# A hybrid layer with expert retrieval: the second tile's diagonal and state products, gate and norm behind the first head's retrieval

## What was changed

In `front_steps(0)` the first tile's turns, B/C and off products go ahead of `y_n` and the last `z`; the second tile's `b_diag`, `b_state`, `z_gate` and `b_n` leave the front. In `first_tile()` they come behind the first head's retrieval and `g_exp(0)`, with two output parts of the second tile behind them; `b_n` stands between the third and fourth step of the second head's retrieval; the second tile's `y_t` follows it, and the order of the remaining output parts and query parts changes. The copies of the second tile's `y_t` "b" are ScalarE's now. So that both tiles' scan inputs can stand at once, the first tile's lie in three places of the u ring, and the second tile's where the convolved x was (`18432 + 4096` on). Two kept blocks get places among the keys and values of later tiles and are loaded early.

```diff
@@ front_steps
-        out += bias + c[:2] + z[:1] + [step for steps in beside for step in steps] + [("y_n", g)] + z[3:] + mixed
-        out += first[1:4] + second[:1] + first[4:6] + o[:1] + first[6:] + [("z_silu", g)] + gates[:1]
-        out += second[1:4] + [("b_n", 0, 1)] + second[4:6] + o[1:2] + second[6:] + gates[1:] + [("b_n", 1, 1)]
+        out += bias + c[:2] + z[:1] + [step for steps in beside for step in steps] + first[1:5] + [("y_n", g)] + first[5:6] + z[3:] + mixed
+        out += first[6:] + [("z_silu", g)] + second[:1] + gates[:1] + second[1:4] + [("b_n", 0, 1)] + o[:1] + second[4:6] + o[1:2]
@@ first_tile
-    out = first[:1] + turned_norm(0)[1:] + [("n2", 0, 1)] + [("y_t", "b", 1, half) for half in range(2)]
-    out += first[1:] + [("un", 0)] + first_keys + own_o(1, (1, 0)) + tops[0] + [("g_exp", 0)] + tops[1] + [("g_norm", 0)]
-    out += own_o(1, (1, 1), (0, 2)) + second[:1] + own_o(1, (0, 3)) + second[1:]
+    scan = scan_steps(1)[6:]
+    out = first[:1] + turned_norm(0)[1:] + [("n2", 0, 1)] + first[1:] + [("un", 0)] + first_keys + tops[0] + [("g_exp", 0)]
+    out += scan + [("z_gate", 1)] + own_o(1, (1, 0), (1, 1)) + tops[1][:3] + [("b_n", 1, 1)] + tops[1][3:] + [("g_norm", 0)]
+    out += [("y_t", "b", 1, half) for half in range(2)] + second[:1] + own_o(1, (0, 2)) + second[1:] + own_o(1, (0, 3))
@@ by_scalar
-def by_scalar(kind, t):
+def by_scalar(kind, t, which=None):
-    return t < LAST if kind == "g_t" else t >= (1 if kind == "n2_t" else GT)
+    return t < LAST if kind == "g_t" else t >= (1 if kind == "n2_t" or which == "b" else GT)
@@ Trunk
+        self.xdt_second = cut(18432 + 4096, 1024)
+        self.xend_second = cut(18432 + 5120, 1024)
-        homes = [self.scores[:, 1]] + [self.v_ring[:, at:at + 2, :] for at in (6, 0, 2, 4)]
-        self.kept_block = {u: pieces(home) for u, home in zip(KEPT_BLOCKS, homes)}
+        self.kept_block = {u: pieces(home) for u, home in zip(KEPT_BLOCKS, (self.scores[:, 1], self.v_ring[:, 6:8, :], self.v_ring[:, 0:2, :]))}
+        self.kept_block[KEPT_BLOCKS[3]] = self.kT_c[:, :, GT:, :].rearrange("p a t n -> p a (t n)")
+        self.kept_block[KEPT_BLOCKS[4]] = self.v_c[:, GT:, :]
+    def xdt_of(self, t):
+        return (self.u_ring[:, 0, :], self.xdt_second)[t] if t < GT else self.xdt
+    def xend_of(self, t):
+        return (self.u_ring[:, 1, :], self.xend_second)[t] if t < GT else self.xend
+    def junk_of(self, g):
+        return self.junk if g else self.u_ring[:, 3, :512]
+    def y_b_of(self, t):
+        return self.y_b[:, t % GT, :] if t else self.u_ring[:, 2, :]
@@ sync_program
-        elif step == ("b_diag", 1, 1):
-            filled(step)
+        elif step == ("x", 0, 9):
             load_kept(U_O + 7)
-        elif step == ("b_n", 1, 1):
-            sp.wait_ge(k.bn_full, 2)
+        elif step == ("x", 0, 11):
             load_kept(U_Q + 1)
...
```

More of the change, by code:

```diff
@@ L528, in plan_banks @@
             t = at[1] if kind == "y_t" else at[0]
-            plan.take(step, pool, 1, 4 if kind in ("n1_t", "y_t", "n2_t", "g_t") and by_scalar(kind, t) else singles[kind])
+            plan.take(step, pool, 1, 4 if kind in ("n1_t", "y_t", "n2_t", "g_t") and by_scalar(kind, t, at[0] if kind == "y_t" else None) else singles[kind])
         if n < BEHIND:
@@ L1278, in y_n @@
         for i, part in enumerate(parts):
-            chain.link(act_fn(k.junk, part, ACT.Square, accum_out=k.ms[:, 2 + i:3 + i]))
+            chain.link(act_fn(k.junk_of(g), part, ACT.Square, accum_out=k.ms[:, 2 + i:3 + i]))
         root(k.ms[:, 2:6], 512).then_inc(k.yn_root, 1)
@@ L1539, in scalar_program @@
             n1_t(*at)
-        elif kind == "y_t" and by_scalar("y_t", at[1]):
+        elif kind == "y_t" and by_scalar("y_t", at[1], at[0]):
             y_t(*at)
@@ L1746, in b_turn @@
         cols = slice(c * B_HALF, (c + 1) * B_HALF)
-        tt(heads(k.xdt[:, cols]), heads(ps), of_heads(k.dt, t, c), ALU.mult).then_inc(copied_, 1)
+        tt(heads(k.xdt_of(t)[:, cols]), heads(ps), of_heads(k.dt, t, c), ALU.mult).then_inc(copied_, 1)
         if t < GT:
-            tt(heads(k.y_b[:, t % GT, cols]), heads(ps), spread_heads(k.rows[:, 2, c * 8:c * 8 + 8], 8), ALU.mult).then_inc(copied_, 1)
+            tt(heads(k.y_b_of(t)[:, cols]), heads(ps), spread_heads(k.rows[:, 2, c * 8:c * 8 + 8], 8), ALU.mult).then_inc(copied_, 1)
     def b_cb(t):
@@ L1761, in b_off @@
         if t < GT:
-            tt(heads(k.xend[:, cols]), heads(ps), of_heads(k.from_start, t, c), ALU.mult).then_inc(copied_, 1)
+            tt(heads(k.xend_of(t)[:, cols]), heads(ps), of_heads(k.from_start, t, c), ALU.mult).then_inc(copied_, 1)
         tt(heads(k.state[:, cols]), heads(k.state[:, cols]), of_heads(k.whole, t, c), ALU.mult).then_inc(k.state_full, 1)
@@ L1770, in b_off @@
         copied(("b_turn", t, c))
[L1771 to L1772 removed]
+        y = k.y_b_of(t)[:, cols]
+        tt(y, y, k.xend_of(t)[:, cols], ALU.add).then_inc(k.off_added, 1)
         dve.wait_ge(k.off_added, o + 1)
[L1774 removed]
+        tt(heads(k.xend_of(t)[:, cols]), heads(k.xdt_of(t)[:, cols]), of_heads(k.to_end, t, c), ALU.mult).then_inc(k.xend_full, 1)
     def b_diag(t, c):
         _, ps, copied_ = filled(("b_diag", t, c))
[L1778 removed]
+        y = k.y_b_of(t)[:, c * B_HALF:(c + 1) * B_HALF]
         tt(y, ps, y, ALU.add).then_inc(copied_, 1)
@@ L2175, in y_t @@
             pe.wait_ge(k.bn_full, t + 1)
-            src = k.y_b[:, t % GT, half * 512:(half + 1) * 512]
+            src = k.y_b_of(t)[:, half * 512:(half + 1) * 512]
         else:
@@ L2284, in b_diag @@
             hd = c * 8 + j
-            last = mm(ps[:, j * HD:(j + 1) * HD], k.seg_of(t)[:, hd, :], k.xdt[:, hd * HD:(hd + 1) * HD], start=True, stop=True)
+            last = mm(ps[:, j * HD:(j + 1) * HD], k.seg_of(t)[:, hd, :], k.xdt_of(t)[:, hd * HD:(hd + 1) * HD], start=True, stop=True)
         last.then_inc(filled, 1)
@@ L2291, in b_state @@
         ps, filled = open_(("b_state", t, c))
-        mm(ps, k.bnat[:, c * P:(c + 1) * P], k.xend[:, half_of_b(c)], start=True, stop=True).then_inc(filled, 1)
+        mm(ps, k.bnat[:, c * P:(c + 1) * P], k.xend_of(t)[:, half_of_b(c)], start=True, stop=True).then_inc(filled, 1)
     def z(t, u):
```

16 lines of the change are left out of this document (6 added, 10 removed).

## The program it belongs to

```python
u = rmsnorm(h, mix_norm[i])
proj = u @ w_in[i]
qkv_a, in_b, qkv_c = jnp.split(proj, [A_QKV, A_QKV + B_IN], axis=-1)
y_a = mixer_a(...); y_b = mixer_b(...); y_c = mixer_c(...)
h = h + jnp.concatenate([y_a, y_b, y_c], axis=-1) @ w_out[i]
h = h + peer_ffn(rmsnorm(h, ffn_norm[i]), ...)
gate = jax.nn.sigmoid(rmsnorm(h, ple_norm[i]) @ ple_w_gate[i])
h = h + gate * (p[i] @ ple_w_proj[i])
```

```python
y_diag = jnp.einsum("bclhs,bcshp->bclhp", cb * decay, x * dt)  # shortened
chunk_states = jnp.einsum("bclhn,bclhp->bchpn", bm * decay_to_end[..., None], xdt)
y = y_diag + y_off + x * d_skip
y = rmsnorm(y * jax.nn.silu(z), out_gain)
```

```python
top_s, top_i = lax.top_k(sc, PEER_TOPK)          # for each half of the key
best_s, best_pos = lax.top_k(cand_s, PEER_TOPK)  # of the 16 x 16 sums
act = jax.nn.gelu(jnp.einsum("td,ted->te", xt, ue)) * gt
return jnp.einsum("te,ted->td", act, ve)
```

## The kernel as it stood

| | us |
|---|---|
| median of 3 runs | 3267.48 (3265.82 to 3267.98) |
| profiled execution | 3262.15 |
| its span | 3260.4 |

### One profiled run, no edit

One profiled execution on the slowest core, in us unless ns is written; L12 is line 12 of the kernel. 1 busy time (PEld: TensorE's weight loads), 2 busy tenths in 40 slices (PEclk: granted clock), 3 DMA queues, 4 the chain that ended last, 5 costly groups with the idle time before them and its releaser, 6 DMA issues.

```text
span 3260.4 us, 34198 instructions
## 1 busy us (share of the span) xinstructions
PE 2376.6 (73%) x11010; PEld 1157.4 (35%) x11010; DVE 2170.8 (67%) x5268; ACT 874.7 (27%) x2248; POOL 1964.9 (60%) x2064
## 2 busy tenths in 40 slices
PE   8999897878888778778778777768765545555446
PEld 4754455433343445333333545233321111111111
DVE  1345878876565887695566778695657776777750
ACT  3452333342222233331222333331211111111100
POOL 0003466766556667676656657676657777777764
PEclk9999998898998877869889888868887767777768
DMA  5346999999999999999999999999999999999995
GB/s 197 134 182 234 397 420 419 417 418 398 421 420 421 420 419 410 420 403 421 420 420 421 418 393 417 420 400 421 421 419 419 419 419 419 419 419 419 420 412 236
DMA packets 332297, 1267.11 MB, mean 389 GB/s; under 512 B 37289, under 2 KB 43601, under 8 KB 313433
## 3 DMA queue, kind: packets, MB, share of 16 engines
q0 software_dynamic: 294912, 1073.87, 81.1%
q1 hardware_dynamic: 37208, 191.05, 14.6%
HBM read 1256.22 MB, written 12.09 MB: 389 GB/s over the span
## 4 chain that ended last, share of the span: by engine, by line
DMA 29%; POOL 14%; PE 12%; DVE 6%; issue 6%; ACT 0%; POOLq 0%; SPq 0%; DVEq 0%; ACTq 0%
DMA v_ring<-peer_v,idx_v 17%; DMA u_ring<-peer_u,idx_u 9%; POOL v_ring L1081 6%; POOL u_ring L1064 6%; PE ps L2400 5%; DVE u_ring L1894 3%; DMA front<-peer_u,idx_u 3%; PE ps L2091 2%; POOL front L1081 2%; POOL front L1064 1%; PE ps L2224 1%; PE ps L2306 1%; PE ps L2320 1%; DMA front<-c_bias_all 1%; PE ps L2192 1%
## 5 line engine op out<-in xcount | busy, mean ns | idle before, releaser
L1894 DVE CUSTOM_DVE_ANT_0 u_ring<-u_ring,ps 128x1024 f32<-128x1024 f32 x920 | 1108.6, 1218 | 531.0 <-DMA u_ring<-peer_u,idx_u 524.7
L1064 POOL DMA_INDIRECT u_ring<-peer_u,idx_u x920 | 881.6, 958 | 650.5 <-DVE idx_u L1864 270.4
L1081 POOL DMA_INDIRECT v_ring<-peer_v,idx_v x924 | 884.1, 957 | 535.3 <-PE ps L2400 283.2
L2400 PE MATMUL ps<-v_ring,spread 128*32 128x512 f32 x3696 | 708.6, 840 | 653.4 <-DMA v_ring<-peer_v,idx_v 578.3
L2400 PEld LDWEIGHTS ps<-v_ring,spread 128*32 128x32 f32 x3696 | 140.9, 134 | 970.0 <-issue 968.4
L2091 PE MATMUL ps<-front 128*128 128x512 f32 x864 | 383.3, 599 | 0.0
L2091 PEld LDWEIGHTS ps<-front 128*128 128x128 f32 x864 | 162.1, 191 | 219.5 <-issue 219.1
L2400 PE MATMUL ps<-front,spread 128*32 128x512 f32 x400 | 131.5, 877 | 110.1 <-DMA v_ring<-peer_v,idx_v 87.2
L2224 PE MATMUL ps<-front 128*128 128x256 f32 x768 | 184.9, 395 | 2.1 <-DVE soft L1716 2.1
L1894 DVE CUSTOM_DVE_ANT_0 front<-front,ps 128x1024 f32<-128x1024 f32 x104 | 126.4, 1219 | 72.4 <-DMA front<-peer_u,idx_u 70.8
L2224 PEld LDWEIGHTS ps<-front 128*128 128x128 f32 x768 | 147.5, 198 | 56.7 <-issue 36.7
(11 more groups left out here) (278 smaller groups left out, 3209.2 us busy)
## 6 DMA issues: line engine op xcount, KB each, us to landing
front<-weight_blocks SPq DMA_DIRECT2D x135, 1024.0 KB, 7.7
v_ring<-peer_v,idx_v POOLq DMA_INDIRECT x924, 14.4
u_ring<-peer_u,idx_u POOLq DMA_INDIRECT x920, 14.2
front<-x SPq DMA_DIRECT2D x14, 512.0 KB, 7.5
front<-c_bias_all SPq DMA_DIRECT2D x32, 192.0 KB, 5.7
front<-keys_turned SPq DMA_DIRECT2D x4, 1024.0 KB, 11.8
v_ring<-weight_blocks SPq DMA_DIRECT2D x4, 1024.0 KB, 5.5
front<-ple_w_gate SPq DMA_DIRECT2D x1, 4096.0 KB
```

Source lines behind the costliest of these rows:

```text
L1064: nc.gpsimd.indirect_dma_start(row, None, io["peer_u"][0], bass.IndirectOffsetOnAxis(ap=k.idx_u[:, t % 2, j:j + 1], axis=0)).then_inc(here ...
L1081: nc.gpsimd.indirect_dma_start(row, None, io["peer_v"][0], bass.IndirectOffsetOnAxis(ap=k.idx_v[:, m % 2, column:column + 1], axis=0)).the ...
L1894: nc.vector.tensor_tensor_reduce(out=row, in0=row, in1=k.un_ps, scale=1.0, scalar=0.0, op0=ALU.mult, op1=ALU.add, accum_out=k.dots[:, t % ...
L2400: last = mm(k.acc_ps[32 * j:32 * j + 32, half * 512:(half + 1) * 512], centres[:, at:at + 32], row[:, half * 512:(half + 1) * 512], start= ...
```

## Measured

New time over old: 1.0018, so close to no change.

| | before | after |
|---|---|---|
| median of 22 runs, us | 3267.82 (3263.20 to 3271.35) | 3273.80 (3271.77 to 3275.44) |
| profiled execution | 3262.15 | 3274.89 |
| its span | 3260.4 | 3273.2 |

The ratio is 1.0018, with a 95% interval of 1.0012 to 1.0024: 3.9 to 7.8 us slower, 6.0 by the medians. The forecast was 3275 for the runs and 3269.9 for the profiled execution; the profiled execution took 3274.89, so the two profiled executions lie 12.7 us apart and the medians 6.0.

What follows compares the result with a forecast made beforehand. TensorE's list up to rows(0) was taken to set the full DMA stream's start. rows(0) 5.9 us later plus 1.8 clock loss gave +7.7, so 3267.5 + 7.7 = 3275 us for the runs, 8-in-10 range 3266 to 3281.

Steps and rivals of the forecast that it cites:

- TensorE's wait ahead of y's transposes: In the first tile, TensorE would wait from 269.4 to 277.4 for tile 1's normalised y: 8.0 us.
- reciprocal behind half of head 1's retrieval: On VectorE, tile 1's norm reciprocal would wait until 276.0, putting ScalarE's scaling at 276.2 in place of 274.6.
- clock loss: Behind TensorE's long wait, a fall of the granted clock would cost 1.8 us, within bounds 0 and 2.2.
- wait for the n2 copy shows: With tile 1's y transposes gone, TensorE's wait for VectorE's last n2 copy shows; gain 0.1, taken as 0.
- The case that was held likeliest, +6.5 or more: The later stream start reaches the end as forecast, with likeliest time 3275 and own range 3272 to 3279; chance 0.53.
- the one below it: No change by measurement: start partly given back (+3.7, 3271) or no clock loss (+5.9, 3273.4); chance 0.34.
- the start of the full stream sets the time: TensorE's list up to rows(0) sets when the full DMA stream starts; its +7.7 us reaches the end.
- the early gather buys nothing without free ring slots: At the u ring, seven early gathers had landed by their dots before too, so an earlier first gather gains nothing.
- The prediction's case for the first dot: On VectorE, the add ahead of the first dot needs the fourth half block: dot at 292.8 against 286.71.
- No clock loss at the earlier trace rows: At the second tile's diagonal products in the old kernel, nothing slowed after TensorE's single 1.67 us wait at 227.48.
- end follows the first gather: Rival: with TensorE's wait below 2 us, the end moves with head 0's indices, -7.5 us to 3260; chance 0.13.
- partly given back: Rival: spare DMA room of 4.0 us from 300 to 380 cuts +7.7 to +3.7, 3271; chance 0.34, shared with no clock loss.

Runs made afterwards that it cites:

- w2: The changed kernel with 68 transposes of a constant on TensorE during its wait ahead of the second tile's y transposes; median 3270.41 us, +2.0 against the kernel before.
- d1: The kernel before with 184 transposes of a constant on TensorE directly ahead of rows(0); median 3288.78 us, +21.6 against the kernel before.
- n1: The changed kernel with VectorE's reciprocal of the second tile's norm behind all of head 1's retrieval; median 3279.70 us, +11.3 against the kernel before.
- c1: The changed kernel reordered: two output parts behind the first keys, query parts before y transposes, rows(0) ahead of second keys; 3260.60 us, -7.8 against before.
- p1: The kernel before, unchanged, profiled once more; that single execution took 3267.02 us.
- after_again: The changed kernel, unchanged, profiled once more; that single execution took 3274.25 us.
- b1: The changed kernel with the second tile's diagonal and state products, gate and norm back in the front; median 3265.27 us, -1.9 against the kernel before.
- n2: The changed kernel with VectorE's reciprocal of the second tile's norm ahead of all of head 1's retrieval; median 3273.10 us, +4.9 against the kernel before.
- f1: The changed kernel with both query parts of heads 2 and 3 ahead of the second tile's y transposes; median 3268.32 us, +1.1 against the kernel before.
- w1: The changed kernel with 50 transposes of a constant on TensorE during its wait ahead of the second tile's y transposes; 3272.71 us, +5.5 against before.

## Looking back

### Why the prediction was right, and where it was not

**The time and its sign were right**, and most of the steps behind it, counted from the mark:

| step | predicted | measured |
|---|---|---|
| first gather against before | −7.5 | −7.8 (79.14 against 86.94 from the mark) |
| TensorE's wait ahead of y's transposes | 8.0 | 7.85 |
| reciprocal behind half of head 1's retrieval | +1.6 on the chain (scaling at 276.2 in place of 274.6) | 1.5 of nothing (276.53 to 278.06) |
| clock loss | 1.8, bounds 0 and 2.2 | 2.1 (rows), 2.1 (w2) |
| rows(0) | +7.7 | +7.5 |
| wait for the n2 copy shows | yes, gain 0 | 0.88 at 252.49, no gain |
| Exp table's effect on dot 2 | about 1 | VectorE's wait ahead of it 4.14 against 3.11 |
| rest of the program | moves along | 2970.4 in both profiles of after, 2967.6 and 2969.0 before |
| rate from 380 on | 417 | 416 |

- *The size of the whole is in part luck.* Between the two first profiles the time grew by 12.7 us, not 7.7: 2.4 at the mark, 7.5 from mark to `rows(0)`, 2.9 behind it. The forecast had only the middle term. It came out near the runs because it was added to a median 5.3 us above the first profile. The case that was held likeliest, +6.5 or more (0.53), was narrowly missed: +6.0 by the medians lies in the one below it (0.34), though not for the reason given there.
- *That the start of the full stream sets the time*: right, shown by d1 (20.2 us in, 21.6 out) and, within its interval, by n1.
- *That the early gather buys nothing without free ring slots*: right as far as this order goes; 18.94 us stood empty. The bound is `rows(0)`, not the gather: c1 has the same first gather and gains. The prediction's case for the first dot (VectorE no better off) is neither needed nor excluded: in d1 the end moved without it, and no run moved the dot alone.
- *No clock loss at the earlier trace rows*: **this step failed.** The text said that after the single wait of 1.67 us nothing slowed. That was one execution. In p1 and d1 the same wait cost 3.2 and 2.9 us. So the forecast took +7.7, which holds against the first profiled execution, and added it to the median of the runs, which holds executions with the loss too. The change removes that wait and its loss. Against p1 the shift at `rows(0)` is 113.15 − 108.85 = +4.3, against the first profile +7.5, and against the mean of the three profiled executions (105.7, 108.9, 108.5 for d1 without its 20.2) +5.5. The runs say +6.0. The 5.3 us by which the median of the runs lay above the profiled execution were the sign that I saw and did not read: of the 4.9 us between the first profile and p1, 3.2 are this fall. How often it comes in the runs isn't known, since only the mean clock of a run is on record.
- *The rival "end follows the first gather"*: it was to decide below a wait of about 2 us. c1 is that case: wait 0.97, and the end 7.8 us earlier, near the rival's −7.5, though not by the gather but because `rows(0)` itself came 5.1 to 8.3 us earlier from the mark.
- *The rival "partly given back"*: for it, 300 to 380 had room. Against it stands the last column: where `rows(0)` is later, the rest is not shorter (2971.7 in d1, 2971.4 in n1, 2967.6 in the first profile before).
- The Trainium skill, "TensorE: Matmul & The Clock Gate", in its part on loop nests, was quoted for an idle of 8 us halving the clock. The rows agree with it in both profiled executions of that wait: a clock of 0.50 from 278 to 283 in after, and in after_again the slow durations shown above.

**Left open.** The mark itself is 2.4 us later in after than before. In after, 1.7 to 2.1 us of that arise at 13 us, where 32 matmuls of mixer A's query projection took 7.14 or 7.15 in before, p1, d1, b1 and n2, and 8.7 to 9.5 in f1, w1, w2, n1 and both profiles each of after and c1, at a granted clock of 1.00 in both cases and with the DMA engines nearly empty. The pairs of profiles of one program agree with each other. But n2, whose list is after's up to the second head's retrieval, took 7.14, so it isn't settled whether this goes with the program or with the execution. No run here changed only this, and its cause isn't known; b1, without it, still has its mark at 190.56, and that isn't explained either. The median times fit the distance from the mark better (within 1.6 us) than the absolute start of `rows(0)` (9.9 in the profiles of after and before, 6.0 in their medians). b1's rest of 2975.4, 4 us above the others, is also unexplained; its median doesn't show it.

### What to carry to other kernels

When products are moved behind a point so that the point comes sooner, add up what they feed: here the way from products to normalised y, over three engines and 20 us long, had only 12 us of TensorE work to cover it, and the difference came back as a wait in front of the bound. Put independent work on both sides of the chain (c1), and find out whose indices open the full stream before shortening the way to another. And where the median of the runs lies above the profiled execution, take a second profile before building a sum on a row of the first.

### What the runs showed of the hardware

- The granted clock fell to 0.50 in or behind waits of TensorE of 1.66 and 1.67 (not in every execution), 2.39, 6.37, 7.85 and 13.51 us. It stayed at 1.00 with 0.42 us, with 0.97 followed by 0.89 us (c1, twice), and with 1.51, 1.60 and 1.03 us a few microseconds apart (f1). So the length of a wait alone doesn't tell in these rows: 1.67 has both outcomes. Each fall cost 1.7 to 3.2 us, and not in the first instructions behind the wait alone: in w1 the transposes right behind it ran at 1.09, the query part after them at 5.30.
- An unfilled wait can cost more than its length: 1.66 + 3.2 us in p1, and 1.67 + 0 in the first profile of the same program.
- A back-to-back stream of fp32 128x128 transposes ran at 0.11 us each (184 in 20.25).
- ScalarE's table load took 1.28 us, and the next activation started 0.01 us behind it (274.95, 276.24). The Trainium skill, "ScalarE: Activation LUTs", on what ACT_TABLE_LOAD costs, gives about 2.7 us with the drain; the rows here show the load alone, and no such gap behind it.
- A 1 MB weight block that lands beside seven indirect gathers of 512 KB was late for its product by 1.5 and 1.6 us in f1, and by 0.53 in b1, where the product stood at 272.24; in after, where it stands at 281.22, by nothing.
